# Mixer attention: difference-head units inside the input product, gate sums added by TensorE

**Trace summary.** One profiled execution on the slowest core, in us unless ns is written; L12 is line 12 of the kernel. 1 busy time (PEld: TensorE's weight loads), 2 busy tenths in 40 slices (PEclk: granted clock), 3 DMA queues, 4 the chain that ended last, 5 costly groups with the idle time before them and its releaser, 6 DMA issues.

```text
span 4225.8 us, 44411 instructions
## 1 busy us (share of the span) xinstructions
PE 3932.6 (93%) x18208; PEld 3285.1 (78%) x18208; DVE 1749.7 (41%) x3104; ACT 1342.8 (32%) x2272; POOL 252.2 (6%) x220
## 2 busy tenths in 40 slices
PE   7998988889989998998889989899999988999999
PEld 6887877778878887886778877787788867777887
DVE  3333545443333325537343335553333255734332
ACT  3223433232232224433232233322322143333221
POOL 0000012100000000008000001000000001000000
PEclk9999998999999999998999999855999998759999
DMA  4332310123323332320223322100233221002332
GB/s 132 95 100 83 85 40 1 46 80 97 97 79 101 95 100 75 91 70 1 70 80 97 98 68 67 44 1 1 80 95 98 85 66 55 1 1 80 98 97 85
DMA packets 235978, 299.26 MB, mean 71 GB/s; under 512 B 10240, under 2 KB 180352, under 8 KB 235776
## 3 DMA queue, kind: packets, MB, share of 16 engines
q1 hardware_dynamic: 235632, 295.70, 23.2%
q10 hardware_dynamic: 144, 0.72, 0.1%
HBM read 294.29 MB, written 2.10 MB: 70 GB/s over the span
## 4 chain that ended last, share of the span: by engine, by line
PE 86%; DVE 7%; ACT 4%; POOL 1%; issue 1%; DMA 0%; SPq 0%; ACTq 0%; DVEq 0%; POOLq 0%
PE ps L320 13%; PE ps L322 13%; PE ps L321 13%; PE ps L351 10%; PE ps L353 10%; PE ps L352 10%; PE ps L734 3%; PE ps L721 3%; PE ps L710 2%; PE ps L993 2%; ACT f_AR L415 1%; PE ps L712 1%; PE ps L711 1%; PE ps L2089 1%; POOL f_H L501 1%
## 5 line engine op out<-in xcount | busy, mean ns | idle before, releaser
L275 DVE TENSOR_TENSOR r_WS<-f_W,r_WS 128x1024 fp32r<-128x1024 f32 (+2 forms) x561 | 676.8, 1207 | 1587.9 <-ACT r_WS L266 1586.9
L266 ACT CAST r_WS<-f_W 128x1024 fp32r<-128x1024 f32 (+2 forms) x561 | 575.6, 1028 | 1564.7 <-PE ps L322 807.5
L320 PE MATMUL ps<-r_X,r_WS 128*128 128x512 f32 x2464 | 964.7, 392 | 7.7 <-DVE r_WS L275 6.9
L322 PE MATMUL ps<-r_X,r_WS 128*128 128x512 f32 x2464 | 960.5, 390 | 0.0
L321 PE MATMUL ps<-r_X,r_WS 128*128 128x512 f32 x2464 | 960.1, 390 | 0.0
L320 PEld LDWEIGHTS ps<-r_X,r_WS 128*128 128x128 f32 x2464 | 464.1, 188 | 104.0 <-DVE r_WS L275 7.1
L322 PEld LDWEIGHTS ps<-r_X,r_WS 128*128 128x128 f32 x2464 | 463.3, 188 | 97.2
L351 PE MATMUL ps<-r_WS,r_AR 128*128 128x512 f32 x1376 | 535.6, 389 | 3.1 <-DVE r_AR L2290 1.5
L321 PEld LDWEIGHTS ps<-r_X,r_WS 128*128 128x128 f32 x2464 | 464.1, 188 | 95.3
L353 PE MATMUL ps<-r_WS,r_AR 128*128 128x512 f32 x1376 | 535.3, 389 | 0.0
L352 PE MATMUL ps<-r_WS,r_AR 128*128 128x512 f32 x1376 | 535.3, 389 | 0.0
(11 more groups left out here) (301 smaller groups left out, 3938.1 us busy)
## 6 DMA issues: line engine op xcount, KB each, us to landing
f_W<-in_ffn_w_gate SPq DMA_DIRECT2D x88, 512.0 KB, 3.7
f_W<-in_ffn_w_up SPq DMA_DIRECT2D x88, 512.0 KB, 3.8
f_W<-in_ffn_w_down SPq DMA_DIRECT2D x88, 512.0 KB, 3.6
f_W<-in_w_gate_up SPq DMA_DIRECT2D x88, 512.0 KB, 3.5
f_W<-in_w_down SPq DMA_DIRECT2D x44, 512.0 KB, 3.7
f_W<-in_odd_w_in SPq DMA_DIRECT2D x40, 512.0 KB, 3.7
f_W<-in_even_w_in SPq DMA_DIRECT2D x24, 512.0 KB, 3.7
f_W<-in_w_in SPq DMA_DIRECT2D x20, 512.0 KB, 3.6
```

The source lines that it names most:

```text
L266: q.e.copy(M.split_of(t)[0], M.raw_of(t)).then_inc(*q.up("w_hi", t))
L275: q.e.tensor_tensor(l, M.raw_of(t), h.bitcast(F32), ALU.subtract).then_inc(*q.up("w_lo", t))
L320: q.e.matmul(bank, wh[:, k - k0, js], x[0][:, k, :], start=(k == 0), stop=False)
L322: mm = q.e.matmul(bank, wl[:, k - k0, js], x[0][:, k, :], start=False, stop=(k == nk - 1))
```

**Old kernel.**

| what | value |
|---|---|
| median of 3 runs | 4226.24 us (4224.77 to 4226.99) |
| the profiled execution: time, span | 4227.76 us, 4225.8 us |
| busy share: TensorE, VectorE, ScalarE, GpSimd | 93%, 41%, 32%, 6% |
| mean granted TensorE clock | 0.911 of full speed |
| TensorE's share of the chain that ended last | 86% |
| second mixer: first product matmul to output projection | about 3396 to 3797 us |
| first mixer: the same | about 2550 to 2954 us |

**Computes.**

```python
proj = rms_norm(x, attn_norm[l]) @ w_in[l]                       # width 2762
fq, fk, fv, ff, dq, dk, dv, sq, sk, sv, iq, ik, iw = split(proj)
# fox: 6 heads of 64, with a decay from the gate sums c
c = cumsum(log_sigmoid(ff + fox_fb[l]), axis=1)
o_fox  = softmax(mask(norm(fq) @ norm(fk).T / 8 + c[t] - c[s])) @ fv
# difference: 4 heads, two score maps of width 32 each
dq, dk = rope(norm(dq)), rope(norm(dk))
o_diff = (softmax(mask(q1 @ k1.T)) - lam * softmax(mask(q2 @ k2.T))) @ dv
o_diff = rms_norm(o_diff, diff_subln[l]) * (1 - lam_init)
# chosen keys: 6 heads of 64, one key head, over the 256 best keys by an index score
score  = sum_h iw_h * relu(iq_h @ ik.T / 8)
o_dsa  = softmax(only(top_k(mask(score), 128), sq @ sk.T / 8)) @ sv
x = x + concat([o_fox, o_diff, o_dsa]) @ w_out[l]
```

**Change tried.** The units become a generator that is advanced beside the input product. The pieces of the product change their order, and generators may advance once per block of k. The 32 difference units come first in the line, then 24 fox and 24 chosen units; a unit starts only when the generators that it names in `needs` have ended. The gate sums of all heads are computed by one set of matmuls with 6 output rows, cut into three parts, and added to the fox scores by one more matmul per unit with a selecting matrix; the fox units' bias instruction on VectorE and the spread rows are gone. The norm of the difference heads becomes a generator of seven steps that begins after the last difference unit. Buffers of the mixer move so that the input halves and the attention's buffers can live together.

```diff
-PIECES = ((Q_IQ, 324), (Q_SQ, 512), (Q_DQ, 512), (Q_FQ, 384), (Q_FK, 384), (Q_FV, 390), (Q_DV, 256))
+PIECES = ((Q_IQ, 324), (Q_DQ, 512), (Q_DV, 256), (Q_FV, 390), (Q_FQ, 384), (Q_FK, 384), (Q_SQ, 512))
...
+    def along(self, g, *name, pace=1):
+        self.beside.append((g, name, pace))
     def advance(self, k=1):
-        for g in list(self.beside):
-            for _ in range(k):
+        for line in list(self.beside):
+            g, name, pace = line
+            for _ in range(k * pace):
...
-def feed_rows(feed, q, M, nk, n, hold=1):
-    for held in held_groups(nk, n, hold)[1]:
+def feed_rows(feed, q, M, nk, n, hold=1, fine=False):
+    kg, order = held_groups(nk, n, hold)
+    for held in order:
         for y in range(len(held)):
-            feed(q, M, y)
+            feed(q, M, y, kg if fine else 1)
...
         for _ in held:
-            q.advance(q.pace)
+            if not fine:
+                q.advance()
...
+            if fine and (y == 0 and m * kg % 4 == 0 if ends else m == 0):
+                q.advance()
...
+def in_line(q, units):
+    begun, at = [], 0
+    while at < len(units) or any(y is not None for y in begun[-5:]):
+        ready = at < len(units) and all(name in q.ended for name in units[at]["needs"])
+        begun.append(at if ready else None)
+        at += ready
+        yield [begun[-1 - k] if len(begun) > k else None for k in (0, 3, 5)]
...
+            if u["add"]:
+                left, right, step = u["add"]
+                q.wait_ge(*step)
+                q.e.matmul(bw, left, right[:, 0:wide], start=True, stop=False)
+            q.e.matmul(b3 if len(kh.shape) == 3 else bw, qh, kh, start=not u["add"], stop=False)
...
-                q.e.scalar_tensor_tensor(u["mask"], row, col, mask, ALU.add, ALU.add).then_inc(*q.up("at_b", n, x))
...
-        order = d[:16] + f[:12] + s[:12] + d[16:] + f[12:] + s[12:]
...
+        return d + f + s
...
-def frows_pe(q, M, X, n, ring):
-    for h in range(6):
...
-                mm = q.e.matmul(M.banks[b][:, i * P:(i + 1) * P], X.F3[:, j, h:h + 1].broadcast_to((P, P)),
-                                M.TRI if j == i else M.ONE, start=(j == 0), stop=(j == i))
...
+            mm = q.e.matmul(M.banks[b][0:6, i * P:(i + 1) * P], X.F3[:, j, :], M.TRI if j == i else M.ONE,
+                            start=(j == 0), stop=(j == i))
...
 def mix_pe(q, M, n):
...
-    ring, side = Ring(range(5)), Ring((5, 6, 7))
+    ring, side = Ring(range(4)), Ring((7,))
+    rs, rt, ro = Ring((4,)), Ring((5,)), Ring((6,))
     for c0, w in PIECES:
-        pe_rows(q, M, n, ("pj", c0), (M.XH, M.XL), 8, w, xr, ring, lambda m: ("pj", n, c0, m))
...
+        pe_rows(q, M, n, ("pj", c0), (M.XH, M.XL), 8, w, xr, ring, lambda m: ("pj", n, c0, m), fine=True)
+        for name in ENDS.get(c0, ()):
...
+            q.along(g, name, n, pace=2)
+        if c0 == Q_DV:
+            q.along(at_pe(q, M, n, X.units(M, n), X.bufs, rs, rt, ro), "attention", n, pace=2)
+    rs.items, rt.items, ro.items = [4, 0, 1], [5, 2], [6, 3]
+    q.finish("attention", n)
     q.finish()
-    q.along(frows_pe(q, M, X, n, Ring((7,))), "gated")
-    at_pe(q, M, n, X.units(M, n), Ring((0, 1, 2)), Ring((3, 4)), Ring((5, 6)), 9, 2)
-    q.finish()
```

More of the change, by code:

```diff
@@ L57, in __init__ @@
         self.e, self.book, self.sems = e, book, sems
-        self.seen, self.count, self.beside = {}, {}, []
+        self.seen, self.count, self.beside, self.ended = {}, {}, [], set()
         self.tile = self.split = self.ropes = 0
-        self.pace, self.named = 1, {}
     def wait_ge(self, *step):
@@ L80, in same, with finish @@
         self.book[step] = self.book[of]
+    def along(self, g, *name, pace=1):
+        self.beside.append((g, name, pace))
     def advance(self, k=1):
-        for g in list(self.beside):
-            for _ in range(k):
+        for line in list(self.beside):
+            g, name, pace = line
+            for _ in range(k * pace):
                 if next(g, 0) is None:
                     continue
-                self.beside.remove(g)
+                self.beside.remove(line)
+                self.ended.add(name)
                 break
[L90 to L104, removed]
+    def finish(self, *name):
+        while self.beside and (not name or name not in self.ended):
+            self.advance()
 class Ring:
@@ L683, in conv_evac_dve, with at_pe @@
         q.e.tensor_copy(dst, M.ps("c_tp", n, j).rearrange("p (c f) -> p c f", f=P)).then_inc(*q.up("c_ev_d", n, j))
[L689 to L693, removed]
+def in_line(q, units):
[5 more added lines that the diff above has]
+        yield [begun[-1 - k] if len(begun) > k else None for k in (0, 3, 5)]
+def at_pe(q, M, n, units, bufs, rs, rt, ro):
+    sb, tb = bufs
+    for x, y3, y5 in in_line(q, units):
+        if x is not None:
             u = units[x]
-            if u["start"]:
-                q.finish_named(u["start"])
             W = (u["i"] + 1) * P
@@ L713, in at_pe @@
                        stop=True).then_inc(*q.up("at_s", n, x))
-        if 0 <= x - 3 < N:
-            y, u = x - 3, units[x - 3]
+        if y3 is not None:
+            y, u = y3, units[y3]
             b, old = M.take(("at_t", n, y), rt.next(), ("at_xd" if y % 2 else "at_xa", n, y))
@@ L734, in at_pe, with at_act @@
                 mm = q.e.matmul(M.banks[o][:, u["slot"] * 64:u["slot"] * 64 + 64],
-                                M.scr[ns + y % nt][:, kb * P:(kb + 1) * P], u["values"](kb),
+                                tb[y % len(tb)][:, kb * P:(kb + 1) * P], u["values"](kb),
                                 start=(kb == 0), stop=(kb == u["i"]))
             mm.then_inc(*q.up("at_v", n, y))
[L738 to L745, removed]
+            if u["then"]:
+                u["then"]["pe"](q)
+        yield
+def at_act(q, M, n, units, bufs):
+    sb, tb = bufs
+    for x, y3, y5 in in_line(q, units):
+        if x is not None:
             u = units[x]
-            if u["start"]:
-                q.finish_named(u["start"])
             W, c = (u["i"] + 1) * P, u["group"] % 3 * 8 + u["slot"]
@@ L752, in at_act, with at_dve @@
                 q.wait_ge("at_done", n, u["group"] - 3)
-            v = M.scr[x % ns][:, 0:W]
+            v = sb[x % len(sb)][:, 0:W]
             q.e.activation(v, v, ACT.Exp, bias=M.st_nm[:, c:c + 1], scale=-1.0,
                            accum_out=M.st_l[:, c:c + 1]).then_inc(*q.up("at_e", n, x))
-        if 0 <= x - 3 < N and (x - 3) % 2 == 0:
-            y, w = x - 3, (units[x - 3]["i"] + 1) * P
+        if y3 is not None and y3 % 2 == 0:
+            y, w = y3, (units[y3]["i"] + 1) * P
             q.wait_ge("at_t", n, y)
[L759 to L769, removed]
+            if y >= len(tb):
+                q.wait_ge("at_v", n, y - len(tb))
+            q.e.copy(tb[y % len(tb)][:, 0:w], M.ps("at_t", n, y)[:, 0:w]).then_inc(*q.up("at_xa", n, y))
+        if y5 is not None and units[y5]["then"]:
+            units[y5]["then"]["act"](q)
+        yield
+def at_dve(q, M, n, units, bufs):
+    sb, tb = bufs
+    for x, y3, y5 in in_line(q, units):
+        if x is not None:
             u = units[x]
-            if u["start"]:
-                q.finish_named(u["start"])
             W, c = (u["i"] + 1) * P, u["group"] % 3 * 8 + u["slot"]
[L774 to L780, removed]
-                q.e.scalar_tensor_tensor(u["mask"], row, col, mask, ALU.add, ALU.add).then_inc(*q.up("at_b", n, x))
-                mask = u["mask"]
-                q.wait_ge("at_b", n, x)
+            sv, bv, mask = sb[x % len(sb)][:, 0:W], M.ps("at_s", n, x)[:, 0:W], u["mask"]
             if u["chosen"]:
@@ L799, in at_dve @@
                                          M.st_l[:, c:c + 1]).then_inc(*q.up("at_l", n, x))
-        if 0 <= x - 3 < N and (x - 3) % 2:
-            y, w = x - 3, (units[x - 3]["i"] + 1) * P
+        if y3 is not None and y3 % 2:
+            y, w = y3, (units[y3]["i"] + 1) * P
             q.wait_ge("at_t", n, y)
[L803 to L815, removed]
+            if y >= len(tb):
+                q.wait_ge("at_v", n, y - len(tb))
+            q.e.tensor_copy(tb[y % len(tb)][:, 0:w], M.ps("at_t", n, y)[:, 0:w]).then_inc(*q.up("at_xd", n, y))
+        if y5 is not None:
+            y, u = y5, units[y5]
+            if u["done"]:
+                g, c, w = u["group"], u["group"] % 3 * 8, u["slot"] + 1
+                bank, r = M.ps("at_o", n, g), M.st_r[:, c:c + w]
+                q.wait_ge("at_l" if u["times"] is not None else "at_e", n, y)
+                q.e.reciprocal(r, M.st_l[:, c:c + w]).then_inc(*q.up("at_r", n, g))
+                q.wait_ge("at_v", n, y)
+                q.wait_ge("at_r", n, g)
+                u["done"](q, n, g, bank, r)
+            if u["then"]:
+                u["then"]["dve"](q)
+        yield
 def scale_heads(q, n, g, dst, bank, r, nh):
@@ L1246, in even_pe @@
     q.along(delta_pe(q, M, E, n, Ring((4, 5, 6, 7))))
-    at_pe(q, M, n, E.units(n), Ring((0, 1)), Ring((2,)), Ring((3,)), 7, 2)
```

(210 more changed lines are left out.)

154 lines of the change are left out of this document (69 added, 85 removed).

**Outcome.** Run time stayed within half a per cent, up by 0.25%.

| | before | after |
|---|---|---|
| median, us | 4225.82 | 4236.99 |
| range, us | 4224.77 to 4227.54 | 4235.62 to 4237.94 |
| ratio to before, 95% interval | | 1.0025 [1.0017, 1.0033] |
| span of the profiled execution, us | 4225.8 | 4235.5 |
| mean granted TensorE clock | 0.911 | 0.915 |

What follows compares the result with a forecast made beforehand. TensorE was taken to bound both mixers, by waits in the product and half clock in attention. Product 200, units 132, matmul 8, ends 10 make 350 us against about 400; twice the gain is 95 us: 4131 us, range 4060 to 4190.

Steps and rivals of the forecast that it cites:

- The step that failed: Each mixer's input product: some 160 us, less most of 22 us idle, plus 48 us of units and 15 us of waits: 200 us.
- the forecast of 350 us a mixer: Each mixer: product 200 us, other units 132, added matmul about 8, starting and ending 10, where it took about 400 us.
- VectorE's crowding by the units and the search: In the product: VectorE also has units and key search, which filled it 40 of 42 us before; 15 us of new waits.
- The price of the units inside: In each mixer's product: 32 units at an estimated 1.5 us each at full clock, 48 us, against 2.75 us at half clock.
- The stretch behind: Behind each product: 48 units 132 us, added matmul about 8 us, starting and ending 10 us.
- The matmul added to each fox unit: Behind each mixer's product: the added matmul costs about 8 us.
- The other 48 units: Behind each mixer's product: they stay at half clock and take 132 us.
- The start: Before the change: a mixer took about 400 us, its product some 160 us.
- The rival that was named: Units halve the product's clock: some 100 and 48 us more a mixer, about 4430 us; slower by over 0.2% had chance 0.10.
- a sign against its rival: Second mixer before the change: the first 40 us of units still ran at clock 0.94, speaking against half clock inside the product.

**Why the prediction was wrong.**

Forecast was 4131 us, a gain of 95 us; measured was a loss of 11 us (4237.0 against 4225.8 us). Below, "product" is the stretch from the first matmul of a mixer's input product to its last one, "behind" the stretch from there to the output projection, and "side work" the generators beside the product apart from the units: norms, rotations, transposes, gate sums, index scores, the search for the chosen keys.

- **The main cause: the change also doubles the steps that the side work takes for each block of k, and TensorE then comes to transposes whose norms, rotations and copies are not done.** Before, there were two steps at a weight tile, which holds two blocks of k in six of the seven pieces; after, two at every block. With the units all behind the product, two steps per block took 4286.1 us and one step 4195.8 us. In the profiled executions 86 of the 87 us of difference lie in the two products. The first went from 157.6 to 198.0 us with no unit in it; TensorE's idle time there went from 12 to 45 us, and its granted clock from 0.98 to 0.91. With the units inside, setting the side work to one step per block took 68 us off the changed kernel (4169.0 us; the units then start later, only 18 of 32 run inside, and GpSimd takes its parts in another order).
- **What in the doubled steps costs is shown in part.** Twice the steps leave half the product matmuls between a step of TensorE and the one that depends on it, and they also give VectorE more work in the product (119 against 91 us in the first one, units behind). The same number of steps, one at a time in twice as many places, took 62 us off the changed kernel (4174.9 us) with VectorE's work in the product unchanged, so the spacing counts. How much is the spacing and how much VectorE's load no run separates.
- **The balance of the parts.** 4226.2 us before; the rest of the change (order of the pieces, gate sums, buffers) with all units behind and one step at every block of k, where the kernel before had two at every second one, takes it to 4195.8 (30 us gained); the doubled steps to 4286.1 (90 lost); moving the units into the product to 4237.0 (49 gained; 27 where the side work takes one step per block, with 18 of 32 units inside). The 30 us are not split further; nothing was run for the gate sums alone, nor for the single steps. GpSimd's order of work differs between the 4286.1 and the 4237.0 us kernel, and the search has a pace of its own behind the product in the 4195.8 us kernel.
- **The step that failed: "the product ... loses most of its 22 us of idle time and gains ... 15 us of new waits: 200 us."** It took 268 to 270 us, and that is some 70 of the 80 us by which the forecast of 350 us a mixer fell short. Idle did not vanish, it doubled (21 to 46 us). Of the 103 us that the first product grew by, the units are 56 us, idle is 25 us, the matmuls of the product itself took 13 us more, being at half clock for longer (times from each matmul's start to the next one's, idle left out: 145 against 132 us), and gate sums and index scores 9 us more. The prediction does not speak of the two steps per block, nor of what they do to the generators that were there before. It gave VectorE's crowding by the units and the search as the reason for new waits. VectorE was indeed crowded in the longest wait, busy 12.5 of 12.8 us, but with rotations, norms, weight splits and the search, before any unit had begun, and the same wait of 12.8 us stands when all units are behind the product.
- **The price of the units inside was too low, but the direction was right.** 48 us were forecast for 32 units; they took 56 us in the first mixer by the same start-to-start times, and TensorE waited 11.7 us for them. Moving them in is still worth 49 us for both mixers together at two steps per block.
- **The stretch behind was nearly right.** 150 us were forecast, 160 measured. The matmul added to each fox unit was mis-sized: about 8 us were forecast, it took 12.5 us by start-to-start times and waits of 1.6 us. The other 48 units do run at half clock, as forecast (0.52).
- **The start was mis-read.** A mixer was put at about 400 us; from the first product matmul to the output projection it was 436 and 411 us. The product itself was sized rightly (about 160 us, measured 166 and 162).
- **The rival that was named, units that pull the clock in the product down to half, came about only in part.** With four pieces and all 32 units at half clock the product would have gained some 148 us a mixer, for 4430 us. About 70 of its 270 us were at half clock, against 27 and 16 us before, and 44 and 39 us with the steps one at a time in twice as many places. With two steps per block but no unit in it, the product had 36 and 48 us.
- **A stroke of luck of the kernel before, seen but not priced.** Its second mixer ran its first units at 0.94, which the prediction took only as a sign against its rival, and took 22 us less behind the product than the first one (248.1 us at 0.63 against 270.0 us at 0.56). After the change both take 160.0 us at 0.52, so the second mixer had less to gain. Why the full clock held in one mixer and not in the other is open.

**What to carry to other kernels.**

When independent lines of work are advanced in step on all engines, the number of steps per piece of cover is a schedule: doubling it to fit new work in also halves the cover of every chain that was there, and an in-order TensorE then stands with ready matmuls behind the wait. Read the changed pacing for each generator, not for the one that it was made for, and put one step in two places sooner than two in one. A stop of TensorE is to be priced with the matmuls that follow at half clock, not by its length alone: here 25 us more of idle time came with 13 us more for the product's own matmuls.

**What the runs showed of the hardware.**

Less idle time did not always come with a higher clock. With four PSUM banks in place of one for the side work until the first unit, idle in each product fell from 46 to 42 us, but the granted clock was 0.84 and 0.86 where it had been 0.87. With that and the steps one at a time in twice as many places together, idle was 25 us at 0.88 in the first product and 0.91 in the second, and with the spread steps alone 29 us at 0.91 and 0.92, in about the same total time. These are single executions, and the one with the four banks alone had the lowest clock of its ten (0.911 over the whole execution, the others up to 0.915), so the small differences are not shown to come from the banks. Idle time and clock have to be read together.

The clock also stayed at its lower level with hardly a stop: the stretch behind the product shows TensorE busy 154 of 160 us at 0.52. So a busy TensorE, as the profile counts it, does not by itself raise the clock. The Trainium skill (TensorE: Matmul & The Clock Gate, section "HAM oscillation — how this bites in real kernels") tells of groups of matmuls that start cold, at the lower clock, after each wait for a DMA. A 12.8 us wait for VectorE in the changed kernel's product agrees, with product matmuls at 0.53 us after it and at 0.34 us 3 us later. That busy stretch at 0.52, though, is no case of it.

In the 12.8 us wait VectorE was slower while GpSimd worked. From 2613.3 to 2620.5 us GpSimd ran eight multiplications; the multiplications of the rotation that fell in that time (128x64, float32) took 0.62 to 0.67 us, and the same ones just after it 0.21 to 0.22 us.
